# A ring of seven expert slots, and one head's query weights kept

## The edit

The ring has seven slots in place of eight. The room of the eighth, 8 KB in each partition, holds a second buffer `w_kept` for query weights. The weights of the last head of a block are loaded into it once, for head 7, and heads 15, 23, 31 and 39 read it there. The load into `w_head` that follows head 14, 22 or 30 is that of the head after the next. The work ahead of the expert stage that borrows slots of the ring borrows others, and the first gather that has to wait for it is the fourth in place of the fifth.

```diff
-RING, GROUPS = 8, 8
+RING, GROUPS = 7, 8
+KEPT = HP - 1
+QUERY_LOADS = [c <= KEPT or c % HP != KEPT for c in range(HEADS)]
...
-        w_head, keys = sb("w_head", [P, KT, 2 * P]), sb("keys", [P, 2, P])
+        w_head, w_kept, keys = sb("w_head", [P, KT, 2 * P]), sb("w_kept", [P, KT, 2 * P]), sb("keys", [P, 2, P])
...
-        late_w = [pieces_of(expert[:, i, :]) for i in (6, 7, 5)]
+        late_w = [pieces_of(expert[:, i, :]) for i in (6, 5, 4)]
...
-        late_from = [expert[:, 4, 512 * u:512 * u + 512] for u in range(LATE_FIRST)]
+        late_from = [expert[:, 3, 512 * u:512 * u + 512] for u in range(LATE_FIRST)]
...
-                if u == 4:
+                if u == 3:
...
-                    if c + 1 < HEADS:
+                    if c + 1 == KEPT:
+                        act.dma_start(w_kept[:, :, :], dr["w_q"][c % HP]).then_inc(w_in, 16)
+                    elif c + 1 < HEADS and QUERY_LOADS[c + 1] and (c == KEPT or c % HP != KEPT):
                         act.dma_start(w_head[:, :, :], dr["w_q"][c % HP]).then_inc(w_in, 16)
+                    elif c + 2 < HEADS and c % HP == KEPT - 1:
+                        act.dma_start(w_head[:, :, :], dr["w_q"][(c + 1) % HP]).then_inc(w_in, 16)
...
-                        pe.wait_ge(w_in, 16 * c + 16)
+                        pe.wait_ge(w_in, 16 * sum(QUERY_LOADS[:c + 1]))
+                        weights = w_kept if c % HP == KEPT else w_head
...
-                                last = nc.tensor.matmul(qs[:, q * P:(q + 1) * P], w_head[:, k, q * P:(q + 1) * P], h2T[:, k, :],
+                                last = nc.tensor.matmul(qs[:, q * P:(q + 1) * P], weights[:, k, q * P:(q + 1) * P], h2T[:, k, :],
```

## What the kernel has to compute

```python
def block(xb):                                    # xb: 128 tokens x 1024
    q = (xb @ w_q).reshape(128, 8, 2, 128)        # 8 heads; w_q is 1024 x 2048
    s1 = einsum('thd,nd->thn', q[:, :, 0], keys1)
    s2 = einsum('thd,nd->thn', q[:, :, 1], keys2)
    v1, i1 = top_k(s1, 16); v2, i2 = top_k(s2, 16)
    sc, ci = top_k(v1[..., :, None] + v2[..., None, :], 16)
    e = 128 * i1[ci // 16] + i2[ci % 16]          # 16 experts per token and head
    act = gelu(einsum('thkd,td->thk', u_tab[e], xb))
    return einsum('thk,thkd->td', softmax(sc) * act, v_tab[e])
```

## Baseline

| what | value |
| --- | --- |
| median of 3 runs | 2818.5 us (2817.75 to 2819.37) |
| the profiled execution | 2816.61 us, its span 2814.9 us |
| busy share of the span | TensorE 87%, VectorE 57%, ScalarE 32%, GpSimd 28% |
| chain that ended last | TensorE 31%, DMA 28%, VectorE 12% |
| waits for gathers in that chain | 25% of the span |
| bytes moved | 951.02 MB, of them 687.39 MB by the gathers' queue |

### Its profile

How to read it: one execution, slowest core, us unless ns; L and a number is a source line. 1 busy time by engine, 2 the same in 40 slices (tenths; PEclk the granted TensorE clock), 3 DMA queues, 4 the chain that set the end, 5 groups by cost and what they waited for, 6 DMA issues and landing times.

```text
span 2814.9 us, 26865 instructions
## 1 busy us (share of the span) xinstructions
PE 2451.0 (87%) x8530; PEld 1364.7 (48%) x8530; DVE 1591.0 (57%) x3736; ACT 899.7 (32%) x2386; POOL 801.1 (28%) x705
## 2 busy tenths in 40 slices
PE   6999999967999778799898898997898998788886
PEld 3555554344888543455444454443554444344332
DVE  2320012211478775798655797556787557666664
ACT  3110111021123332555323554333544324343332
POOL 0111100000133122343333433334343334444452
PEclk9999999988999899999999999999999999989999
DMA  6222325856799789999999999999999999999996
GB/s 254 97 97 97 112 71 224 319 200 229 294 341 377 287 340 421 412 411 384 420 421 421 419 371 408 421 421 422 404 373 420 420 421 411 422 417 420 418 417 279
DMA packets 146016, 951.02 MB, mean 338 GB/s; under 512 B 17186, under 2 KB 28706, under 8 KB 41810
## 3 DMA queue, kind: packets, MB, share of 16 engines
q0 software_dynamic: 96928, 687.39, 59.8%
q1 hardware_dynamic: 35714, 213.68, 19.5%
q10 hardware_dynamic: 13232, 48.24, 4.4%
HBM read 911.44 MB, written 37.81 MB: 337 GB/s over the span
## 4 chain that ended last, share of the span: by engine, by line
PE 31%; DMA 28%; DVE 12%; ACT 3%; DVEq 2%; issue 2%; POOL 1%; ACTq 1%; SPq 0%; POOLq 0%
DMA e_expert<-in_peer_uv,e_idx 25%; PE e_acc L1763 15%; PE e_acc L1692 5%; DVE e_expert L1893 5%; PE e_qs L1778 3%; DMA e_wb<-in_w_out 2%; PE e_A L1674 2%; PE e_B L1674 2%; DVEq L1895 1%; ACT e_diag L1622 1%; POOL e_expert L1506 1%; DVE e_f L1909 1%; ACT e_coef L1615 1%; PE e_A L932 0%; DMA e_expert<-in_w_late 0%
## 5 line engine op out<-in xcount | busy, mean ns | idle before, releaser
L1763 PE MATMUL e_acc<-e_expert,e_diag 128*128 128x512 f32 x2368 | 1134.9, 627 | 225.4 <-ACT e_diag L1622 224.8
L1506 POOL DMA_INDIRECT e_expert<-in_peer_uv,e_idx x640 | 761.0, 1189 | 1461.4 <-PE e_acc L1763 1044.7
L1893 DVE CUSTOM_DVE_ANT_0 e_expert<-e_expert,e_xb 128x1024 f32<-128x1024 f32 x640 | 775.6, 1224 | 464.3 <-DMA e_expert<-in_peer_uv,e_idx 443.4
L1763 PEld LDWEIGHTS e_acc<-e_expert,e_diag 128*128 128x128 f32 x2368 | 456.0, 200 | 819.5 <-issue 487.4
L1612 ACT ACTIVATE e_act<-e_dots 128x2 f32<-128x2 f32 x320 | 65.1, 203 | 784.0 <-DVEq L1895 781.7
L523 PE MATMUL pj<-held,w_chunk 128*128 128x512 f32 x512 | 225.2, 593 | 0.0
L1622 ACT ACTIVATE e_diag<-ident,e_coef 128x128 f32<-128x128 f32 x592 | 206.1, 394 | 21.5 <-issue 0.4
L557 PE MATMUL pj<-w_chunk,held 128*128 128x512 f32 x352 | 160.7, 613 | 12.6 <-DMA w_chunk<-in_w_big 10.4
L1615 ACT ACTIVATE e_coef<-e_act,e_gate 128x1 f32<-128x1 f32 x640 | 153.8, 287 | 22.8 <-issue 0.7
L1778 PEld LDWEIGHTS e_qs<-e_h2T,e_w_head 128*128 128x128 f32 x1280 | 149.6, 194 | 10.7 <-issue 10.4
L1674 PE MATMUL e_B<-e_wb,e_m 128*128 128x512 f32 x320 | 147.0, 605 | 6.1 <-DMA e_wb<-in_w_out 6.1
(11 more groups left out here) (397 smaller groups left out, 2282.3 us busy)
## 6 DMA issues: line engine op xcount, KB each, us to landing
e_wb<-in_w_out SPq DMA_DIRECT2D x60, 1024.0 KB, 9.2
e_w_head<-in_w_q ACTq DMA_DIRECT2D x39, 1024.0 KB, 9.1
w_chunk<-in_w_big SPq DMA_DIRECT2D x18, 2048.0 KB, 9.2
w_chunk<-in_w_mod SPq DMA_DIRECT2D x8, 2048.0 KB, 12.4
e_expert<-in_peer_uv,e_idx POOLq DMA_INDIRECT x640, 13.2
wm<-in_w_mod SPq DMA_DIRECT2D x4, 2048.0 KB, 18.0
e_m<-scratch_mod_rows SPq DMA_DIRECT2D x15, 512.0 KB, 16.1
e_m<-scratch_xbcT SPq DMA_DIRECT2D x7, 1024.0 KB, 13.7
```

The lines of the kernel that those rows point to most:

```text
L1506: nc.gpsimd.indirect_dma_start(expert[:, u % RING, :], None, dr["peer_uv"], bass.IndirectOffsetOnAxis(idx[:, h % 4, s:s + 1], 0)).then_inc ...
L1763: mm = nc.tensor.matmul(acc[:, c * 512:(c + 1) * 512], diag[:, v % RING, :], expert[:, v % RING, D + c * 512:D + (c + 1) * 512], start=Fal ...
L1893: nc.vector.tensor_tensor_reduce(expert[:, u % RING, 0:D], expert[:, u % RING, 0:D], xb[p % 2][:, :], 1.0, 0.0, ALU.mult, ALU.add, dots[:, ...
```

## Expected

The prediction took expert gathers on the DMA to bound the kernel from about 1,050 us on. Minus 10 us for dropped loads plus 11 to 12 for holes gave 2,820 us, range 2,807 to 2,834.

## On the chip

The edit cost 0.70% of the run time.

The change makes the kernel slower: 2840.11 us median of four runs (2838.77 to 2841.14), beside 2818.93 us (2817.75 to 2819.59) before. The ratio is 1.0070, its 95% interval 1.0058 to 1.0083, so 16 to 23 us are lost. The profiled execution took 2840.38 us, its span 2838.6 us.

The account below looks back on a forecast made before the run.

Parts of the forecast that it names:

- dropping four loads of 1 MB is worth 10 us: Query-weight loads of heads 15, 23, 31 and 39, where the DMA is full: 2.5 us each at 421 GB/s, 10 us saved.
- seven slots keep a full stretch full: Full-DMA stretches: with seven slots about four gathers are in flight, not five, which still keeps the DMA full.
- each of six holes: Twice in each of three blocks, during the scan: one gather less under way, up to 2.5 us each; 11 to 12 counted.
- the gathers set the time from about 1,050 us on: From about 1,050 us to the end: expert gathers bound the time; only bytes passed and DMA dry time count.
- ten dry holes in place of six: Stretches just escaping dryness run dry too: ten holes at 2.5 us, 25 less 10, 2,833 us; slower overall had chance 0.35.

## Review

### Why the forecast of 2,820 us missed

The kernel became 21 us slower because one gather less can be ahead of the engines: with seven slots and every load kept it took 2849.7 us, 28 us more than the 2821.3 us of before on that chip. With eight slots of which no more than seven might be in use it took 2861.2 us (a second wait of GpSimd included), so the odd number of slots is not needed for the loss. The four loads that were dropped gave back about 10 us of it.

- That dropping four loads of 1 MB is worth 10 us was right. With eight slots and those loads left out (four heads then fetch other experts, as many), the kernel took 2809.9 us, 11 us less, and 10.0 us of it by the traces fell in the four heads in which the loads would have run. Bytes count where the DMA is full.
- That seven slots keep a full stretch full was nearly right. With seven slots and every load kept, heads 11 to 14, 19 to 22, 27 to 30 and 31 to the end took some 992 us together, as against 991 before, while the time from a gather's issue to its landing fell from 13.2 to 10.7 us, by one gather in the queue. But heads 4 to 6, where the DMA had moved 417 GB/s, moved 402 with the change and took 3 us longer (1 us with the ring of seven alone).
- That each of six holes (some 10 us in which the scan lets slots come free late) costs at most one gather, 11 to 12 us in sum, a count that it did not work out, and 15 at most, was too small. In the trace of the change the three stretches of heads 7 and 8, 15 to 18 and 23 to 26, in which those holes lie, lost 4.2, 7.0 and 9.4 us, 20.6 together (19.3 with the ring of seven alone). In one hole of 30 us the DMA moved 1.5 MB less than before, 3.6 us' worth, though GpSimd's wait for TensorE was the same 11.7 us; two others moved 0.15 and 1.3 MB less, 0.4 and 3.1 us' worth. So the mean price of these three was near, with 2.4 us. What the term missed is that the loss is not confined to the holes: all ten heads of the stretches lose, 1.1 to 3.3 us each. What sets the part outside the three holes stays open.
- The step that failed outright is the first: that the gathers set the time from about 1,050 us on, and that the dry stretches of three blocks are all that counts. Heads 1 to 6, 834 to 1,217 us, were left out of the sum. The change lost 13.5 us in them, the largest single loss, and 10.5 of it by 1,053 us, before the forecast's account begins. In heads 1 to 3 the DMA was at 0.85 of full before and at 0.83 after: by the waits, gathers, VectorE and TensorE waited for one another in turn, and with a slot less they waited longer. With the depth held to seven for heads 0 to 10 only, and eight slots after, the kernel took 2840.9 us, 20 us more than before (part of it the second wait), and the loss was kept to the end.

The terms as the trace of the change has them: 13.5 us in heads 1 to 6, 20.6 in the three hole stretches, 1.7 in heads 9 and 10, 9.3 gained in the other heads from 11 on, where the four loads were dropped, and 2.8 gained before head 1 (a difference that the ring of seven alone doesn't show): 23.7 us by the two profiled executions, 21 by the medians. Why heads 1 to 6 lose so much was read from the traces, not tried by itself: VectorE does part of the products in heads 1 to 5, and GpSimd's wait for a slot rose over heads 1 to 6 from 257.8 to 276.3 us. The path that the forecast named as the strongest to the slow side, ten dry holes in place of six, counted 25 us for them, near the 20.6 of the hole stretches, and ended at 2,833 us; it too had nothing for heads 1 to 6.

### What to carry to other kernels

In this kernel a slot of the ring was worth most where the DMA is not full: look for stretches in which the producer waits for slots and the consumer waits for data by turns (heads 1 to 3, at 0.85 of full, lost 10.5 us in 218), and price the depth there first, and not only in the full stretches, where one slot cost under 2 us in 991. Price holes over the whole stretch in which they lie (here 20.6 us over ten heads, 7.1 of them in the three holes looked at), not by one gather each. An equal room spent on keeping data that is loaded again was worth only its bytes over the full rate, here 1 MB kept for 10 us, against 28 us for 1 MB of depth.

### What was not expected of the hardware

A gather's time to landing fell by 2.6 us (13.2 to 10.6) while the kernel got slower and the fullest windows of 100 us moved the same 421 GB/s: here that time measures the queue's length, and a shorter one is no gain. Holding eight slots to seven by a second wait of GpSimd cost 11 us more than having seven (2861.2 and 2849.7 us). With the second wait a gather started 0.78 us after the end of the product that frees its slot, in place of 0.27; whether that is all of the 11 us stays open.
